# A depthwise convolution in eight array parts, with a values panel by features and a reordered dilated attention

## The edit

The convolution takes two taps at a time: 16 pairs (the last with one tap of zeros). Each pair is eight matmuls, with 64 rows (32 channels at two shifts) and 32 columns. For this, `UP` is copied by sixteen transfers, issued by ScalarE, to `UPX`, which holds each group of 32 channels once unshifted and once shifted by one token. The tap matrices come in one load in place of two. The values half of panel 4 is computed by features, evicted as `VT`, transposed by two extra matmul transposes before the scores, and copied to `VA` by ScalarE. The swapped order of the convolution's output channels goes away. In the dilated layer the first slot's scores are issued inside the last panel of the memory heads, the wait for the memory heads' outputs moves to the first slot's values, and the splitting of the next weight panel's high part moves behind the copy of a slot's output.

```diff
-DIAGS = 18
-TAPS_AT = [6, 5, 4, 5, 5, 6]
+TAP_PAIRS = (CONV_K + 1) // 2
+TAPS_AT = [3, 3, 2, 3, 2, 3]
...
+            act.wait_ge(sem("values_turned"), l + 1)
+            a.mark(act.activation(flat(VA[:]), TB2[0][:, 0:256], ACT.Copy), sem("va_ready"))
             exps(0)
             exps(1)
...
-                        act.dma_start(DG[:]..., diag_in[l][:, 0:P * DIAGS]).then_inc(sem("diag_loaded"), 16)
-                    if u == 9:
-                        act.wait_ge(sem("hval_done"), 2 * STEPS * (l + 1))
-                        act.dma_start(DG2[:]..., diag_in[l][:, P * DIAGS:P * CONV_K]).then_inc(sem("more_diags_loaded"), 16)
+                        act.dma_start(DG[:]..., diag_in[l]).then_inc(sem("diag_loaded"), 16)
...
                 evicted(act, h0 + 9)
+                act.wait_ge(sem("hval_done"), 2 * STEPS * (l + 1))
+                act.wait_ge(sem("up_ready"), l + 1)
+                for g in range(4):
+                    for ct in range(2):
+                        for e in range(2):
+                            o = 64 * ct + 32 * e
+                            act.dma_start(UPX[o:o + 32, g, :], UP[32 * g:32 * g + 32, ct, e:e + TOK + 2 * CONV_PAD]).then_inc(sem("shifted_loaded"), 16)
                 hi_to(h0 + N_IN + N_OUT)
...
                     ins.then_inc(bank_free[i % 4], 1)
-                    if late:
-                        hi_to(s0 + u + 4)
...
                         a.mark(act.activation(MIX2[:, sl, :], M[3][:, 0:256], ACT.Copy), sem("do_ready"))
+                        if p1 + sl < N_MIX2[l]:
+                            hi_to(s0 + p1 + sl + 4)
...
-                        if i == DIAGS:
-                            pe.wait_ge(sem("more_diags_loaded"), 16 * (l + 1))
-                        for ct in range(2):
+                            pe.wait_ge(sem("shifted_loaded"), 16 * 16 * (l + 1))
+                        for g in range(4):
                             for r in range(2):
-                                p, o = slice(64 * r, 64 * r + 64), 64 * (r if ct == 0 else 1 - r)
-                                taps_i = DG[p, i, ct, :] if i < DIAGS else DG2[p, i - DIAGS, ct, :]
-                                ins = pe.matmul(CV[r][o:o + 64, 0:256], taps_i, UP[p, ct, i:i + TOK], start=(i == 0), stop=(i == CONV_K - 1), ...)
+                                p = slice(64 * r, 64 * r + 64)
+                                ins = pe.matmul(CV[r][32 * g:32 * g + 32, 0:256], DG[p, i, g, :], UPX[p, g, 2 * i:2 * i + TOK], start=(i == 0),
+                                                stop=(i == TAP_PAIRS - 1), skip_group_check=True, tile_position=(64 * r, 32 * g))
...
-                    half(h0 + u, "rr" if u == 0 else "cr" if u == 4 else "cc", inst=2 * l if u == 0 else None)
+                    half(h0 + u, "rr" if u == 0 else "cc", inst=2 * l if u == 0 else None)
...
+                for kt in range(2):
+                    ins = pe.transpose(TB2[0][:, P * kt:P * kt + P], VT[:, P * kt:P * kt + P], cst("ident"))
+                ins.then_inc(sem("values_turned"), 1)
                 scores(0)
...
-                                 panel=lambda n: mixing_panel(1 + n))
-                    pe.wait_ge(sem("o_ready"), 16 + MEM_H * (l + 1))
-                    slot_scores(0)
+                                 panel=lambda n: mixing_panel(1 + n, lambda c: slot_scores(0) if n == MEM_H and c == 0 else None))
                     slot_scores(1)
...
                         if sl >= 1:
                             pe.wait_ge(sem("do_ready"), sl)
+                        else:
+                            pe.wait_ge(sem("o_ready"), 16 + MEM_H * (l + 1))
```

More of the change, by code:

```diff
@@ L181, in build @@
         EG = at("eg", [P, 2 * TOK])
-        UP = at("up", [P, 2, TOK + 2 * CONV_PAD])
+        UP = at("up", [P, 2, TOK + 2 * CONV_PAD + 1])
         W = at("w", [P, 2 * TOK])
@@ L187, in build @@
         SCN = at("scn", [P, 2 * TOK])
-        DG2 = at("dg2", [P, CONV_K - DIAGS, 2, 64], off=cursor[0])
+        UPX = at("upx", [P, 4, TOK + 2 * CONV_PAD], off=cursor[0])
         TOT = [at("tot0", [P, 2, TOK]), at("tot1", [P, 2, TOK // 2])]
         SS = at("ss", [P, 2, 2, 512])
-        DG = at("dg", [P, DIAGS, 2, 64])
+        DG = at("dg", [P, TAP_PAIRS, 4, 32])
         QK = at("qk", [P, 5, TOK])
         VA = at("va", [P, TT, P])
+        VT = W[:, 0:TOK]
         r1 = cursor[0]
@@ L551, in _ @@
                     if u == 1:
-                        act.dma_start(DG[:].rearrange("p i c m -> p (i c m)"), diag_in[l][:, 0:P * DIAGS]).then_inc(sem("diag_loaded"), 16)
-                    if u == 9:
-                        act.wait_ge(sem("hval_done"), 2 * STEPS * (l + 1))
-                        act.dma_start(DG2[:].rearrange("p i c m -> p (i c m)"), diag_in[l][:, P * DIAGS:P * CONV_K]).then_inc(sem("more_diags_loaded"), 16)
+                        act.dma_start(DG[:].rearrange("p i c m -> p (i c m)"), diag_in[l]).then_inc(sem("diag_loaded"), 16)
                     act.wait_ge(hp_used, i + 1)
@@ L561, in _ @@
                         act.activation(QK[:, 4, :], b[:, 0:256], ACT.Copy)
-                        ins = act.activation(flat(VA[:]), b[:, 256:512], ACT.Copy)
+                        ins = act.activation(VT, b[:, 256:512], ACT.Copy)
                     elif u in (2, 3, 8):
@@ L1181, in _ @@
                 for ct in range(2):
[L1182 to L1186, removed]
+                    v.mark(dve.tensor_scalar(AC[:, 256 * ct:256 * ct + 256], CV[ct][:, 0:256], par(l, "cb", ct), None, ALU.add), sem("cy0_ready"))
+                dve.wait_ge(sem("cy0_ready"), 2 * (l + 1))
                 mix_low(3, 4, 4 * l + 2)
@@ L1839, in taps @@
                             pe.wait_ge(sem("diag_loaded"), 16 * (l + 1))
-                        if i == DIAGS:
-                            pe.wait_ge(sem("more_diags_loaded"), 16 * (l + 1))
-                        for ct in range(2):
+                            pe.wait_ge(sem("shifted_loaded"), 16 * 16 * (l + 1))
+                        for g in range(4):
                             for r in range(2):
-                                p, o = slice(64 * r, 64 * r + 64), 64 * (r if ct == 0 else 1 - r)
-                                taps_i = DG[p, i, ct, :] if i < DIAGS else DG2[p, i - DIAGS, ct, :]
-                                ins = pe.matmul(CV[r][o:o + 64, 0:256], taps_i, UP[p, ct, i:i + TOK], start=(i == 0), stop=(i == CONV_K - 1),
-                                                skip_group_check=True)
-                                if i == CONV_K - 1 and ct == 1:
+                                p = slice(64 * r, 64 * r + 64)
+                                ins = pe.matmul(CV[r][32 * g:32 * g + 32, 0:256], DG[p, i, g, :], UPX[p, g, 2 * i:2 * i + TOK], start=(i == 0),
+                                                stop=(i == TAP_PAIRS - 1), skip_group_check=True, tile_position=(64 * r, 32 * g))
+                                if i == TAP_PAIRS - 1 and g == 3:
                                     ins.then_inc(sem("taps_done"), 1)
@@ L1897, in turn @@
                         pe.wait_ge(sem("pt_ready"), g - 1)
+                    elif n == 0:
+                        pe.wait_ge(sem("va_ready"), l + 1)
                     for kt in range(2):
@@ L1946, in channel_sums @@
                         if (u, tt, k) == (0, 0, 2):
-                            over_channels(("cy0_ready", 4), AC, M[0], "csum_done")
+                            over_channels(("cy0_ready", 2), AC, M[0], "csum_done")
                             pe.wait_ge(sem("mixl_ready"), 4 * l + 2)
@@ L2117, in _ @@
                     evicted(pe, s0)
-                    attention_pe(16 + 4 * l, MEM_H, lambda n: QM[64 * (n % 2):64 * (n % 2) + 64, n // 2, :],
-                                 lambda n: KVL[64 * (n % 2):64 * (n % 2) + 64, 256 * (n // 2):256 * (n // 2) + 256],
-                                 lambda n, kt: KVL[:, 512 + 256 * kt + 64 * n:512 + 256 * kt + 64 * n + 64], lambda n: 64 * (n % 2), PM2, PT2,
-                                 panel=lambda n: mixing_panel(1 + n))
-                    p1 = MEM_H + 2
-                    pe.wait_ge(sem("o_ready"), 16 + MEM_H * (l + 1))
                     def slot_scores(n):
@@ L2133, in slot_scores @@
                         ins.then_inc(sem("dsc_done"), 1)
-                    slot_scores(0)
+                    attention_pe(16 + 4 * l, MEM_H, lambda n: QM[64 * (n % 2):64 * (n % 2) + 64, n // 2, :],
+                                 lambda n: KVL[64 * (n % 2):64 * (n % 2) + 64, 256 * (n // 2):256 * (n // 2) + 256],
+                                 lambda n, kt: KVL[:, 512 + 256 * kt + 64 * n:512 + 256 * kt + 64 * n + 64], lambda n: 64 * (n % 2), PM2, PT2,
+                                 panel=lambda n: mixing_panel(1 + n, lambda c: slot_scores(0) if n == MEM_H and c == 0 else None))
+                    p1 = MEM_H + 2
                     slot_scores(1)
@@ L2416, in _order_out @@
     heads = np.arange(512).reshape(8, HEAD)
```

(18 more changed lines are left out.)

## The program it belongs to

```python
# first block, each of two layers
z = rms_norm(x, norm_mix[l]) @ w_in[l]
q_a, k_a, v_a, q_h, i_h, f_fw, f_bw, g_h, a_c, g_c = jnp.split(z, splits, axis=-1)
o_att = block_attention(rope(norm(q_a)), rope(norm(k_a)), v_a)      # 8 heads of 64, 2 key heads
o_hg = hgrn2_bidirectional(q_h, i_h, f_fw, f_bw, g_h, ...)          # gated recurrence
u = a_c * jax.nn.sigmoid(g_c)                                       # 256 tokens x 256 channels
y = conv(u, w_dw, taps=31, one filter per channel, padding=15)
o_cv = silu(layer_norm(y + b_dw, ln_g, ln_b))
x = x + concatenate([o_att, o_hg, o_cv]) @ w_out[l]
# second block, layer 1: six slots, three dilations over the same keys,
# weighted by the softmax of their log sums, then joined with memory attention
```

## The kernel as it stood

| What | Before |
| --- | --- |
| Time, median of 3 (lowest to highest) | 2612.06 us (2611.37 to 2613.58) |
| Profiled execution's own time | 2611.21 us |
| Its span in the trace | 2608.7 us |
| TensorE busy | 2561.0 us, 98% |
| VectorE busy | 1689.4 us, 65% |
| ScalarE busy | 1325.3 us, 51% |
| Granted TensorE clock, mean | 0.999 |
| Chain that ended last | TensorE 89%, VectorE 9%, ScalarE 1%, issue 1% |

### One profiled run, no edit

One profiled execution on the slowest core, in us unless ns is written; L12 is line 12 of the kernel. 1 busy time (PEld: TensorE's weight loads), 2 busy tenths in 40 slices (PEclk: granted clock), 3 DMA queues, 4 the chain that ended last, 5 costly groups with the idle time before them and its releaser, 6 DMA issues.

```text
span 2608.7 us, 45616 instructions
## 1 busy us (share of the span) xinstructions
PE 2561.0 (98%) x18636; PEld 2336.0 (90%) x18636; DVE 1689.4 (65%) x2681; ACT 1325.3 (51%) x1591; POOL 163.1 (6%) x74
## 2 busy tenths in 40 slices
PE   8999999999999999999999999999999999999998
PEld 7789898898889999999999888988999999999887
DVE  5776457664466999555555666577999555555666
ACT  4455343553364678544444444444678544444442
POOL 0000000000004500000000000004400000000000
PEclk9999999999999999999999999999999999999999
DMA  6255552455535456765656675524456865656672
GB/s 247 95 184 193 197 210 95 151 197 199 192 119 211 147 193 235 299 226 209 223 208 221 227 273 184 213 81 180 148 192 236 298 224 211 225 207 222 226 273 102
DMA packets 75007, 520.14 MB, mean 199 GB/s; under 512 B 8352, under 2 KB 8624, under 8 KB 18928
## 3 DMA queue, kind: packets, MB, share of 16 engines
q1 hardware_dynamic: 58592, 424.70, 45.4%
q0 software_dynamic: 10208, 43.45, 4.8%
q10 hardware_dynamic: 6064, 49.97, 4.7%
HBM read 478.25 MB, written 39.85 MB: 199 GB/s over the span
## 4 chain that ended last, share of the span: by engine, by line
PE 89%; DVE 9%; ACT 1%; issue 1%; DMA 0%; ACTq 0%; DVEq 0%
PE lin L1650 17%; PE lin L1652 17%; PE lin L1651 17%; PE m L1651 9%; PE m L1650 9%; PE m L1652 9%; PE m L2274 4%; DVE lo L1006 1%; PE m L1784 1%; PE lin L1846 1%; PE m L1805 1%; PE m L2248 0%; PE m L2131 0%; PE m L1817 0%; DVE eq L1481 0%
## 5 line engine op out<-in xcount | busy, mean ns | idle before, releaser
L1006 DVE TENSOR_TENSOR lo<-raw,hi 128x2048 fp32r<-128x2048 f32 x351 | 802.3, 2291 | 633.7 <-ACT hi L469 632.7
L469 ACT ACTIVATE hi<-raw 128x2048 fp32r<-128x2048 f32 x403 | 770.1, 1913 | 443.4 <-PE m L1652 331.7
L1650 PE MATMUL lin<-xh,hi 128*128 128x256 f32 x3344 | 943.7, 282 | 7.4 <-DVE lo L1006 4.6
L1651 PE MATMUL lin<-xl,hi 128*128 128x256 f32 x3344 | 925.2, 277 | 0.0
L1652 PE MATMUL lin<-xh,lo 128*128 128x256 f32 x3344 | 925.1, 277 | 0.0
L1650 PEld LDWEIGHTS lin<-xh,hi 128*128 128x128 f32 x3344 | 628.3, 188 | 14.8 <-issue 5.7
L1651 PEld LDWEIGHTS lin<-xl,hi 128*128 128x128 f32 x3344 | 628.5, 188 | 3.7 <-issue 1.0
L1652 PEld LDWEIGHTS lin<-xh,lo 128*128 128x128 f32 x3344 | 628.1, 188 | 0.0
L1650 PE MATMUL m<-hi,ah 128*128 128x512 f32 x1024 | 398.9, 390 | 0.0
L1651 PE MATMUL m<-lo,ah 128*128 128x512 f32 x1024 | 398.8, 389 | 0.0
L1652 PE MATMUL m<-hi,al 128*128 128x512 f32 x1024 | 398.7, 389 | 0.0
(11 more groups left out here) (354 smaller groups left out, 2759.1 us busy)
## 6 DMA issues: line engine op xcount, KB each, us to landing
raw<-stream SPq DMA_DIRECT2D x403, 1024.0 KB, 4.8
gate_table<-stg ACTq DMA_DIRECT2D x16, 2048.0 KB, 10.6
g<-gate_table POOLq DMA_DIRECT2D x32, 1024.0 KB, 8.3
rows<-rows ACTq DMA_DIRECT2D x4, 1024.0 KB, 7.6
memh<-mem_turned_scratch POOLq DMA_DIRECT2D x3, 1024.0 KB, 5.1
meml<-mem_turned_scratch POOLq DMA_DIRECT2D x3, 1024.0 KB, 8.3
dg<-taps ACTq DMA_DIRECT2D x2, 1152.0 KB, 9.1
x_scratch<-x ACTq DMA_DIRECT2D x2, 1024.0 KB, 4.7
```

What stands on the lines that cost most here:

```text
L469: act.activation(HI[i % SLOTS][:], RAW[:, i % SLOTS, :], ACT.Copy).then_inc(hi_ready, 1)
L1006: dve.tensor_tensor(low_part(i), RAW[:, i % SLOTS, :], HI[i % SLOTS][:].bitcast(F32), ALU.subtract).then_inc(lo_ready, 1)
L1650: pe.matmul(out_, ah, bh, start=first, stop=False, **kw)
L1651: pe.matmul(out_, ah, bl, start=False, stop=False, **kw)
```

## Expected

TensorE, working 98% of the span, was taken to bound the kernel where the change acts. Values 5.4, less 1 for transposes, plus 4 dilated and 1 convolution gave 9.4 us off 2612.06: 2603 us, range 2595 to 2611.

## On the chip

The edit hardly moved the run time (+0.21%).

| What | Before | After |
| --- | --- | --- |
| Time, median (lowest to highest) | 2611.88 us (2611.15 to 2614.48) | 2617.18 us (2616.68 to 2620.16) |
| Span of the profiled execution | 2608.7 us | 2615.8 us |
| TensorE busy | 2561.0 us | 2548.7 us |
| Granted TensorE clock, mean | 0.999 | 0.996 |

Timed side by side, 16 runs each, the ratio is 1.0021, with a 95% interval of 1.0014 to 1.0028. TensorE has 12.3 us less to do and the kernel takes 5.3 us more.

The account below looks back on a forecast made before the run.

Parts of the forecast that it names:

- the price of an issue: Sixteen transfers issued by ScalarE before the softmax: 0.335 us an issue, 5.4 us in all, then 2 to 3 to land.
- the size of the delay: Softmax and convolution start: first exponential near 115 us instead of 110.18, first taps near 116.
- the full worth given to the saved TensorE time: Convolution: sixteen tap pairs take 6.8 us instead of 13.2, 6.4 us less a layer, set against the delay.
- worst case: Issues at 0.45 us each and slower eight column parts lose 5 us a layer: 2613 us; 2618 without the dilated saving.
- the delay eats the saving: Convolution with its copies: the late start takes up the 6.4 us saved, leaving 0 to 1 us a layer gained.
- The pace of the matmuls: Convolution: a group of four products issues each 0.22 us; sixteen tap pairs at that pace take 6.8 us.
- Values panel: Values half of the panel: 24 wide matmuls replace 48 narrow ones, saving 2.7 us a layer, 5.4 in all.
- The two transposes: Transposes added for the values panel: a cost of about 0.5 us a layer.
- Dilated layer: Dilated attention: hiding the first score group in a panel saves about 3 us, the panel's split about 1 more.
- moving the split of a panel: Dilated attention: taking the split off the chain to the last outputs saves about 1 us.
- the one term for the convolution with its copies: Convolution and its sixteen copies: 0 to 1 us a layer gained, entered in the sum as 1 us.

Follow-up runs that it names:

- the fourteen of mixed form: Seven transfers a layer, from SBUF or DRAM with 32 or 128 partitions, replace the change's sixteen copies; taps read UP: 2603.05 us, one run, beside 2612.34 before.

## Afterwards

### Why the prediction was wrong

The forecast was 2603 us, faster, and the kernel took 2617.2 us, slower. The main cause is the sixteen small shifted copies that the new convolution needs. Their issues hold ScalarE for 10.2 us a layer just before the softmax, the taps wait 8.8 us a layer for the last of them, and without the copies the same kernel took 2597.4 us, 19.8 us less. The step that failed is the price of an issue, and with it the size of the delay; two smaller terms, the half clock and the full worth given to the saved TensorE time, failed on the same side. Below, "the stage" runs from the eviction of the last input panel to the copy of the last softmax heads' output: 29.3 us before, 36.6 and 35.9 us in the two layers after.

- **The price of an issue failed.** The forecast put sixteen issues at 0.335 us each, 5.4 us in all, from a row of four lone stores of 256 KB. They took 0.612 us each and 10.2 us together. Other rows of the kernel before already warned of it: loads issued one behind the other took 0.44 to 0.51 us each at the kernel's start, and a later one of 8 KB 0.61. The Trainium skill (DMA: Bandwidth & Descriptors, "Issuing engines are not separate DMA queues") says that the time to start a transfer is usually small beside the transfer; here one issue of 0.61 us is a third of the 1.9 us from issue to landing, and sixteen in a row on one engine are five times as long. The forecast's worst case, 0.45 us an issue, was still too low. That its worst time, 2618 us, lies near the measured one is luck: it was reached with slower array parts and no saving in the dilated layer, neither of which came.
- **The delay came where it was described, at about twice the size.** The forecast had the first exponential near 115 us and the first taps near 116; they started at 117.8 and 117.0, and counted from the last panel's eviction, which came 2.4 us earlier, they are 10 and 9 us later than before. The right mechanism had the wrong size, and the forecast's "the delay eats the saving" became a loss of 7.3 and 6.6 us in that stage, in the first and the second layer.
- **Either half of the delay is enough.** With the copies issued by ScalarE but the taps not waiting, the kernel took 2618.8 us, because the second scores wait 9.2 us for ScalarE's first exponential; with the copies on SyncE and ScalarE free, 2619.2 us, because the taps wait 8.8 us. The forecast had not separated the two: mending one queue would not have mended the time.
- **The clock was left out.** After the 8.7 idle us TensorE was granted 0.50 of its clock, in the first layer for 4.7 us of work, in the second for 3.3; there, three tap pairs and the second scores ran at half pace. In the first layer that work took 4.93 us where it took 2.69 without copies, so the clock cost 2.2 us. With the 8.8 us by which the taps start later, this is the whole difference of the stage with and without copies (36.60 - 25.54 = 11.06 us). The Trainium skill (TensorE: Matmul & The Clock Gate, "What's actually happening") gives 1.2 GHz for an idle array and 2.4 GHz for a busy one; the trace agrees, with 0.50 behind the gap and 1.00 in the same stretch of the kernel without copies.
- **The pace of the matmuls held.** A group of eight matmuls of 64 rows and 32 columns takes 0.22 us, as a group of four of 64 by 64 did. (At the 0.22 us that the forecast names, 31 taps of two groups are 13.6 us and 16 pairs 7.0, not 13.2 and 6.8; the saving moves by 0.2 us.) The Trainium skill (TensorEngine Tiling (Array Packing), "Available Configurations") lists eight tiles of 64 by 32, and the eight start within 0.05 us of each other here at full clock.
- **The saved TensorE time was counted whole.** The forecast set 6.4 us a layer against the delay. With the old convolution TensorE is busy for 28.6 of the stage's 29.59 us, with the new one without copies for 22.3 of 25.54: 6.3 us less work, but only 4.05 us less time. The rest comes back as waits for the softmax, where the old convolution had none: 0.9 and 0.6 us for ScalarE and 0.8 for VectorE in the first layer. VectorE does take 13.3 us without a gap for six heads, as forecast, also without copies (110.27 to 123.53), but it does not set the pace alone: from the third head's maximum to the last output the stage takes 22.2 us with the old convolution and 19.43 with the new one, with or without copies.
- **Values panel: right.** The panel, from the eviction of the one ahead of it to its own, took 5.44 us instead of 8.03 in both layers, 2.6 us less; 2.7 was forecast. The two transposes cost 0.33 us a layer where 0.5 was forecast.
- **Dilated layer: about half.** 2.2 us came where 4 were forecast. The group of scores that moved into a panel still takes its 1.3 us of TensorE there; only its waits go (2.8 us of waits before the first three groups became 1.2). And moving the split of a panel shortened the wait for the last outputs' low parts only from 2.2 to 1.9 us.

Without the convolution the other parts gave 6.3 us (2605.0 us measured) where 8.4 were forecast. The sign was lost in the one term for the convolution with its copies: forecast at 1 us gained, it came to 11.6 us lost (6.3 us gained without it, 5.3 us lost with it).

### What to carry to other kernels

Price a new transfer by what it holds of the engine that issues it, from the dear rows of the profile and not the cheapest, and multiply by the number: sixteen small ones can cost more than the matmuls they save. An issue of four times the bytes cost no more here, so fewer and larger copies would be the first thing to try; no run here shows that they mend this kernel. Look at what the issuing engine does next and at who waits for the last landing; two engines held by the same copies must both be freed before any time comes back. An engine that has stood idle may also come back at half clock: add that to the price of the wait. And work moved off a chain into another engine's busy stretch only saves its waits.

### What the runs showed of the hardware that was not expected

- An issue of a transfer with rows of 1144 bytes took 0.50 to 0.62 us of ScalarE's queue, from SBUF or DRAM, with 32 or 128 partitions (one of the fourteen of mixed form, from DRAM, took 1.35); on SyncE's queue the sixteen copies took 0.59 us each (median).
- A 36 KB copy from SBUF to SBUF landed 1.8 to 1.9 us after its issue started, on either queue.
- 8.7 us without matmuls left TensorE at half clock (0.50 granted) for the next 4.7 us of work in the first layer and 3.3 us in the second.
